# Hybrid trunk kernel: VectorE's program order in the mixing layers rewritten to follow TensorE's, table building cut into pieces, powers of the poles on GpSimd

## Chip, cores and metric

One core of one Trainium2 chip. The time is device microseconds of one execution of the whole program. The kernel before takes 2046.4 us (median of three runs, 2045.75 to 2050.02). Engines: PE is TensorE, DVE is VectorE, ACT is ScalarE, POOL is GpSimd, SP is SyncE, which issues the transfers of the weights.

## What is computed

Two layers on 256 tokens of 1024 numbers, float32. Each layer has a mixing part, cross-attention to a second sequence and a feed-forward part, each on an RMS-normalised copy of `h` and added to `h`. Layer 0 has a dense feed-forward part, layer 1 eight experts of which each token takes two. The change touches the mixing parts and the dense feed-forward part, in which the tables of layer 1 are built. The mixing part, cut from the reference:

```
proj = hn @ w_in[i]
u_conv, u_ssm = proj[..., :c0], proj[..., c0:c1]
g_a, g_b = jnp.split(jax.nn.sigmoid(proj[..., c1:]), 2, axis=-1)
y_a = conv_branch(u_conv, ...)   # GLU, causal conv of 31 taps on 512 channels, LayerNorm, silu, @ w_conv_pw
y_b = ssm_branch(u_ssm, ...)     # 2048 complex states, scan over positions, gelu, GLU through w_ssm_glu
h = h + (g_a * y_a + g_b * y_b) @ w_out[i]
```

## The kernel before

**Weights.** The trunk's weights come in chunks of 1 MB in an order written out by hand (`make_plan`, with `MIX` for the mixing parts). SP loads them into a ring of three buffers (`ring`, L620); it loads chunk n only when chunk n-3 is given back. For exact products every weight is split: ScalarE writes a high half (`w_hi`, L656), VectorE the rest (`w_lo`, L659), and TensorE multiplies three times (L772 to L774, or L775 to L777). The low half gives the ring's buffer back. There are three buffers of halves; the high half of split m waits until TensorE is done with split m-3. The chunks of keys and values (`w_kv`) and the tables of the state space are not split: TensorE reads them in the ring, and its last matmul on one gives the buffer back. `Splitter.upto(name)` makes all halves up to two chunks ahead of a task, and every `result(name)` calls it before it waits for the task; `Splitter.to(m)` makes them up to a number.

**Order.** TensorE follows the plan strictly, through a ring of six PSUM banks. The other engines are programs of their own, in their own written order, with semaphores between them. Nothing is reordered at run time: an instruction that waits holds back all behind it on its engine.

**Tasks of a mixing part**, by the names in the code:
- `hT`: transposes of the normalised input. `cg`, `ca`: gate and value of the convolution's GLU, two tasks each. `us`: the input of the state space, two chunks.
- `memT`, layer 0 only: transposes of the second sequence, for keys and values. `v`, `k`: values and keys, float32 matmuls on unsplit chunks (L808, L828).
- Tables: `ct`, then for q = 0 to 3 `gx` and `kt`. VectorE makes the operands, `x_powers` for `gx` and `c_powers` for `kt` (six products and sums each, L1618 to L1620, and in `c_powers` also two copies into `brep`, L1642); `t_close` finishes `kt`, and GpSimd stores the parts to device memory (`store_tables`), from where they come back as chunks. `matrices` (L1591 to L1607) makes their raw material. `turns` (L561 to L585) makes a table of rotations by doubling, in two calls of half the states each. `powers` (L1554 to L1576 and twelve small operations more) makes the first powers of the poles, 39 instructions on VectorE.
- `inj` injects the input into the states; `states(jh)`, on VectorE, rotates, scans and rotates back, in two halves; `y` multiplies out; ScalarE applies gelu; `to_tokens` and `yT` transpose; `y_low` makes the low half of the result for `zg` and `za`, the two sides of the GLU, each in two parts; `glu` merges them.
- `gt` 0 to 3: gate logits, two chunks each.
- The convolution: 124 instructions on VectorE (`conv_taps`, L541 and L542), strewn between the other work. Then `mean`, `var`, `rs` on TensorE for the LayerNorm, with VectorE's centering (L1881), scaling and swish between them, ScalarE's square and tanh, and `ya` with the last weights. `mT` transposes the merged result, `out` multiplies it.

**Feed-forward part of layer 0** (L1393 to L1412 on ScalarE, L1990 to L2026 on VectorE): eleven blocks b with `fgu` (two chunks), silu on ScalarE, a product into `h1` on VectorE (L1997), transposes `fT` of the block before, and its halves `a_hi` and `a_lo` (L1545); after blocks 4, 8 and 11 the part products with `w_down` (`fdn`). Beside it the tables of layer 1 are built: `matrices(1)` at b = 0, a half of `turns` at b = 1 and 2, `x_powers` and `c_powers` together at b = 3, 5, 7 and 9 (`BUILD_DVE`), `gx` and `kt` on TensorE one block later (`BUILD_PE`).

VectorE's order in layer 0, before:

```
for q in range(4):
    if q > 0:
        t_close(0, q - 1)
    x_powers(0, q)
    c_powers(0, q)
    conv_taps(14 if q < 2 else 8)
t_close(0, 3)
split.upto(("gt", l, 0, 1))
conv_taps(12)
...
states(0)
states(1)
split.upto(("gt", l, 1, 1))
conv_taps(24)
```

## Time and profile before

| | |
|---|---|
| median of three runs | 2046.4 us |
| the profiled execution | 2048.26 us, of which the profile's span is 2046.5 us |
| TensorE busy in the span | 1851.6 us, 90% |
| VectorE, ScalarE, GpSimd busy | 77%, 54%, 3% |
| granted TensorE clock, mean | 0.953 of full speed |
| bytes moved | 501.69 MB, mean 245 GB/s |
| mixing part of layer 0 | up to about 311 us |
| feed-forward part of layer 0 | about 411 to 655 us |
| mixing part of layer 1 | about 655 to 878 us |
| attention of layer 1 and the experts | from about 878 us |

How to read it: the span is the profiled execution from its first to its last instruction. Busy times overlap; what counts is what TensorE waits for, stage by stage. The views give for each instruction its start, its duration, and in square brackets the idle time of its engine before it and what ended it. "DVEq" as releaser is VectorE's queue: a semaphore raised by an instruction that does no other work. Matmul durations overlap (they are pipelined), so stretches are compared by their starts and ends.

### The profile page before, as it was taken

How to read it: one execution, taken by the hardware profiler on the slowest of the kernel's cores; microseconds unless marked ns; L12 is line 12 of the kernel's file. 1: busy time of each engine (PE TensorE's matmuls, PEld its weight loads, DVE VectorE, ACT ScalarE, POOL GpSimd, SP SyncE). 2: the span in 40 equal slices, each digit the busy share in tenths (PEclk: the TensorE clock that was granted, in tenths of full speed). 3: DMA queues.
4: the chain of work that ended last, by engine and by line, in shares of the span. 5: the costliest groups of instructions: out<-in, count | busy, mean ns of one | idle time of the engine just before them, and what ended most of it. 6: DMA issues, size and time to landing. Idle time of an engine off the chain costs nothing.

```text
span 2046.5 us, 27400 instructions
## 1 busy us (share of the span) xinstructions
PE 1851.6 (90%) x8715; PEld 1519.9 (74%) x8715; DVE 1584.1 (77%) x2150; ACT 1109.3 (54%) x1302; POOL 52.9 (3%) x100
## 2 busy tenths in 40 slices
PE   5698588898987996989799999999999999999996
PEld 5467477776776875778688787887878878788785
DVE  5987765587656585664798898988989889898897
ACT  4022244342433112443477776877768778677685
POOL 2010001000000000010100000000000000000000
PEclk9799798998997998989899999999999999999998
DMA  6164444334554455442799999999999999999994
GB/s 200 62 217 153 146 162 134 124 123 158 182 185 134 135 176 176 151 165 85 240 368 352 306 376 302 365 363 306 376 303 369 361 304 374 304 368 355 302 373 168
DMA packets 357717, 501.69 MB, mean 245 GB/s; under 512 B 12361, under 2 KB 292313, under 8 KB 356329
## 3 DMA queue, kind: packets, MB, share of 16 engines
q1 hardware_dynamic: 352928, 486.58, 70.2%
q0 software_dynamic: 3680, 12.62, 1.8%
q10 hardware_dynamic: 1000, 1.27, 0.2%
q8 instruction: 40, 0.66, 0.1%
q14 instruction: 69, 0.56, 0.1%
HBM read 488.89 MB, written 11.53 MB: 245 GB/s over the span
## 4 chain that ended last, share of the span: by engine, by line
PE 67%; DVE 20%; issue 7%; ACT 4%; DMA 1%; DVEq 1%; POOL 0%; ACTq 0%; POOLq 0%; SPq 0%
PE ps L772 17%; PE ps L774 17%; PE ps L773 17%; DVE w_lo L680 4%; PE ps L828 3%; PE ps L808 3%; DVE w_lo L659 3%; ACT w_hi L677 1%; DVE arena L542 1%; PE ps L775 1%; PE ps L776 1%; PE ps L777 1%; PE ps L1144 1%; DMA ring<-in_w_in 1%; PE ps L1090 1%
## 5 line engine op out<-in xcount | busy, mean ns | idle before, releaser
L772 PE MATMUL ps<-w_hi,x_hi 128*128 128x512 f32 x1296 | 526.5, 406 | 65.0 <-DVE w_lo L659 40.5
L774 PE MATMUL ps<-w_hi,x_lo 128*128 128x512 f32 x1296 | 512.6, 396 | 0.0
L773 PE MATMUL ps<-w_lo,x_hi 128*128 128x512 f32 x1296 | 512.0, 395 | 0.0
L680 DVE TENSOR_TENSOR w_lo<-ring,w_hi 128x1024 fp32r<-128x1024 f32 x294 | 345.2, 1227 | 30.0 <-ACT w_hi L677 19.0
L659 DVE TENSOR_TENSOR w_lo<-ring,w_hi 128x2048 fp32r<-128x2048 f32 x97 | 221.3, 2291 | 168.6 <-ACT w_hi L656 165.4
L772 PEld LDWEIGHTS ps<-w_hi,x_hi 128*128 128x128 f32 x1296 | 248.3, 192 | 128.5 <-issue 40.7
L656 ACT ACTIVATE w_hi<-ring 128x2048 fp32r<-128x2048 f32 x97 | 185.7, 1916 | 259.3 <-PE ps L774 210.0
L677 ACT ACTIVATE w_hi<-ring 128x1024 fp32r<-128x1024 f32 x288 | 288.8, 1053 | 21.5 <-PE ps L774 19.0
L772 PE MATMUL ps<-w_hi,a_hi 128*128 128x512 f32 x696 | 277.0, 398 | 17.2 <-DVEq L1510 10.1
L774 PEld LDWEIGHTS ps<-w_hi,x_lo 128*128 128x128 f32 x1296 | 247.7, 191 | 54.4
L773 PEld LDWEIGHTS ps<-w_lo,x_hi 128*128 128x128 f32 x1296 | 248.9, 192 | 50.8 <-issue 1.7
L773 PE MATMUL ps<-w_lo,a_hi 128*128 128x512 f32 x696 | 274.5, 394 | 0.0
L774 PE MATMUL ps<-w_hi,a_lo 128*128 128x512 f32 x696 | 274.1, 394 | 0.0
L680 DVE TENSOR_TENSOR w_lo<-trigT,w_hi 128x1024 fp32r<-128x1024 f32 x192 | 224.3, 1219 | 7.3 <-DVE arena L2147 3.3
L677 ACT ACTIVATE w_hi<-trigT 128x1024 fp32r<-128x1024 f32 x192 | 194.1, 1053 | 14.1 <-PE ps L774 14.1
L772 PEld LDWEIGHTS ps<-w_hi,a_hi 128*128 128x128 f32 x696 | 132.9, 191 | 46.2 <-issue 18.6
L774 PEld LDWEIGHTS ps<-w_hi,a_lo 128*128 128x128 f32 x696 | 132.9, 191 | 28.2
L773 PEld LDWEIGHTS ps<-w_lo,a_hi 128*128 128x128 f32 x696 | 133.1, 191 | 27.3
L680 DVE TENSOR_TENSOR w_lo<-memT,w_hi 128x1024 fp32r<-128x1024 f32 x96 | 113.8, 1220 | 10.2 <-ACT w_hi L677 5.3
L680 DVE TENSOR_TENSOR w_lo<-v,w_hi 128x1024 fp32r<-128x1024 f32 x96 | 113.1, 1220 | 5.6 <-DVE arena L2147 3.1
L1450 ACT ACTIVATE arena<-ps 128x256 f32<-128x256 f32 x112 | 43.2, 385 | 134.0 <-PE ps L774 133.9
L677 ACT ACTIVATE w_hi<-v 128x1024 fp32r<-128x1024 f32 x96 | 97.0, 1053 | 4.7 <-PE ps L774 4.7
(285 smaller groups left out, 2066.0 us busy)
## 6 DMA issues: line engine op xcount, KB each, us to landing
ring<-in_moe_w_gate_up SPq DMA_DIRECT2D x214, 512.0 KB
trigT<-in_moe_w_gate_up SPq DMA_DIRECT2D x112, 512.0 KB
trigT<-in_moe_w_down SPq DMA_DIRECT2D x40, 1024.0 KB
ring<-in_moe_w_down SPq DMA_DIRECT2D x40, 1024.0 KB
memT<-in_moe_w_gate_up SPq DMA_DIRECT2D x64, 512.0 KB
v<-in_moe_w_gate_up SPq DMA_DIRECT2D x64, 512.0 KB
ring<-in_w_in SPq DMA_DIRECT2D x28, 1024.0 KB
ring<-in_ffn_w_gate_up SPq DMA_DIRECT2D x44, 512.0 KB
```

Source lines behind the costliest of these rows:

```text
L542: return E.scalar_tensor_tensor(conv[:, c, :], src, w, conv[:, c, :], ALU.mult, ALU.add)
L656: self.eng.activation(w_hi[:, m % SPLITS, :], ring[:, n % RAW, :], ACT.Copy).then_inc(hi_done, 1)
L659: self.eng.tensor_tensor(w_lo[:, m % SPLITS, :], ring[:, n % RAW, :], w_hi[:, m % SPLITS, :].bitcast(F32), ALU.subtract).then_inc(low_done ...
L677: self.eng.activation(hi, src, ACT.Copy).then_inc(hi_done, 1)
L680: self.eng.tensor_tensor(lo, src, hi.bitcast(F32), ALU.subtract).then_inc(low_done[self.who], 1)
L772: pe.matmul(o, hi, w_h, start=start, stop=False)
L773: pe.matmul(o, hi, w_l, start=False, stop=False)
L774: return pe.matmul(o, lo, w_h, start=False, stop=stop)
L775: pe.matmul(o, w_h, hi, start=start, stop=False)
L808: ins = pe.matmul(os[t], hi[:, kk, tok_], w_h[:, w], start=start, stop=stop)
L828: ins = pe.matmul(oo, w_h[:, w], hi[:, k, :], start=(k == 0), stop=(k == KD - 1))
L1450: nc.scalar.activation(sil[:, b % 4, :], o[:, 0:256], ACT.Silu).then_inc(sil_ready, 1)
```

## The change

- Layer 0, VectorE: `powers` goes to GpSimd, with scratch of its own; the halves of the two `us` chunks are made by `split.to(5)` and `split.to(6)` around `matrices`; `turns` moves behind the last `t_close` and its stores, as one call over all states; low halves are made one at a time at written places (`low`), some inside `states`; the taps are dealt out anew; the low halves of `memT`'s share on VectorE go to ScalarE, and so do the copies into `brep` (`b_copies`).
- `MIX`: in layer 0 `gx` 3 and `kt` 3 come after both last `k` pieces, `gt` 2 before `y`, and `mean`, `var`, `rs` stand between `zg` and `za` further back; in layer 1 `var` and `rs` move ahead of `zg`. VectorE's order follows: in layer 0 `glu(0)` ahead of the LayerNorm, in layer 1 behind it.
- Feed-forward part: VectorE and ScalarE make the halves of the next block, and of one chunk more, before they build. `turns` is cut by lengths over b = 1, 2, 3. `x_powers` stands at b = 4, 6, 8, 10 and `c_powers` at b = 5, 7, 9, 11; `gx` and `kt` for q = 0, 1, 2 at b = 5, 7, 9 on TensorE, and for q = 3 behind `hT` of layer 1, with their copies, `t_close` and stores.
- `brep` now lies where `decay` lies, so `decay` is filled later (`decays`). The functions `center`, `variance`, `scaled`, `swished` hold instructions that stood in line before.

The diff, cut to its core:

```
@@ -116,6 +116,8 @@
     for l in range(L):
         for i in range(4):
             add([("hT", l, i)])
+        if l == 1:
+            tables(3)
         for kind, n0 in (("cg", CW), ("ca", 0)):
             for i in range(2):
                 add([(kind, l, i)], [(("c", "w_in", l, n0 + 256 * i), True, "dve")])
...
             elif kind == "y":
                 add([("y", l, 0)], [(("tab", l, TAB_Q), False, None)])
                 add([("y", l, 1)], [(("tab", l, i), False, None) for i in (TAB_T, TAB_Q + 1)])
-            else:
-                add([("mean", l)])
-        for n in range(2):
-            for kind, n0, low in (("zg", D, "dve"), ("za", 0, "dve")):
-                if n == 0 and kind == "za":
-                    add([("var", l)])
-                add([(kind, l, n, t) for t in range(TT)], [(("a", "w_ssm_glu", l, n0 + BLK * n, 0), True, low)])
-            if n == 0:
-                add([("rs", l)])
-        for n in range(2):
-            add([("ya", l, n, t) for t in range(TT)], [(("a", "w_conv_pw", l, BLK * n, 0), True, "dve")])
+            elif kind in ("zg", "za", "ya"):
+                name, n0 = {"zg": ("w_ssm_glu", D), "za": ("w_ssm_glu", 0), "ya": ("w_conv_pw", 0)}[kind]
+                n = item[1]
+                add([(kind, l, n, t) for t in range(TT)], [(("a", name, l, n0 + BLK * n, 0), True, "dve")])
+            elif kind in ("mean", "var", "rs"):
+                add([(kind, l)])
...
@@ -220,12 +217,13 @@
 
 TAB_G, TAB_T, TAB_Q, TABS = 0, 2, 3, 5
 MIX = ([("us",), ("memT",), ("ct",), ("v", 0), ("gx", 0), ("kt", 0), ("v", 1), ("gx", 1), ("kt", 1), ("k", 0, 0), ("k", 0, 1),
-        ("gx", 2), ("kt", 2), ("k", 1, 0), ("gx", 3), ("kt", 3), ("k", 1, 1), ("gt", 0), ("inj",), ("gt", 1), ("y",),
-        ("gt", 2), ("yT",), ("mean",), ("gt", 3)],
+        ("gx", 2), ("kt", 2), ("k", 1, 0), ("k", 1, 1), ("gx", 3), ("kt", 3), ("gt", 0), ("inj",), ("gt", 1), ("gt", 2), ("y",),
+        ("gt", 3), ("yT",), ("zg", 0), ("za", 0), ("mean",), ("zg", 1), ("var",), ("za", 1), ("rs",), ("ln",),
+        ("ya", 0), ("ya", 1)],
        [("us",), ("v", 0), ("inj",), ("v", 1), ("k", 0, 0), ("k", 0, 1), ("gt", 0), ("y",), ("k", 1, 0), ("k", 1, 1), ("yT",),
-        ("gt", 1), ("mean",), ("gt", 2), ("gt", 3)])
-BUILD_PE = (4, 6, 8, 10)
-BUILD_DVE = (3, 5, 7, 9)
+        ("gt", 1), ("mean",), ("gt", 2), ("var",), ("gt", 3), ("rs",), ("zg", 0), ("ln",), ("za", 0), ("zg", 1), ("za", 1),
+        ("ya", 0), ("ya", 1)])
+BUILD_PE = (5, 7, 9)
 
...
-        brep = hn[:, 1, :].rearrange("p (r j s n) -> p r j s n", r=2, j=JQ, s=LC)
+        brep = decay.rearrange("p j c -> p (j c)").rearrange("p (r j s n) -> p r j s n", r=2, j=JQ, s=LC)
...
-        ttmp = gates[:, 1, 1024:2048].rearrange("p (i n) -> p i n", i=4)
+        ttmp = [tp, arena[:, 8192:10240].rearrange("p (i n) -> p i n", i=4)]
...
-        def turns(V, step, settle, l, j0, count):
+        def turns(V, step, settle, l, lengths):
 
             S = {name: sm[:, k, :] for k, name in enumerate(SMALL)}
-            c, s = (turn[:, r, j0:j0 + count, :] for r in range(2))
-            c4, s4 = (S[n][:, l * ST + j0:l * ST + j0 + count].unsqueeze(2) for n in ("c4", "s4"))
-            step(V.memset(c[:, :, 0:1], 1.0))
-            step(V.memset(s[:, :, 0:1], 0.0))
-            step(V.tensor_copy(c[:, :, 1:2], c4))
-            step(V.tensor_copy(s[:, :, 1:2], s4))
-            settle()
-            n = 2
-            while n < NC:
+            c, s = (turn[:, r, :, :] for r in range(2))
+            c4, s4 = (S[n][:, l * ST:(l + 1) * ST].unsqueeze(2) for n in ("c4", "s4"))
+            for n in lengths:
...
                 need(cq_ready, 1)
+                need(brep_ready, 2)
...
                 transposes([("hT", l, i) for i in range(4)], hn, hn_ready)
+                if l == 1:
+                    x_columns(1, 3)
+                    responses(1, 3)
...
-                        need(memT_act, 4)
-                        need(memT_dve, 2)
+                        need(memT_act, 8)
...
+            def b_copies(l, q):
+                if q > 0:
+                    act.wait_ge(mm_done, AT[("kt", l, q - 1)] + 1)
+                act.wait_ge(bd_ready, l + 1)
+                for r in range(2):
+                    b_ = bd[:, r, JQ * q:JQ * (q + 1)].rearrange("p j q h -> p j (q h)")
+                    nc.scalar.activation(brep[:, r], b_.unsqueeze(2).to_broadcast([P, JQ, LC, 2 * GH]),
+                                         ACT.Copy).then_inc(brep_ready, 1)
...
+                        if b + 1 < FBLK:
+                            split.to(splits_before(TRUNK.bound[("fgu", b + 1, 1)] + 1))
                         if b == 1:
                             c_copies(1)
+                            b_copies(1, 0)
                         if b in BUILD_PE:
-                            x_copies(1, BUILD_PE.index(b))
-                            t_copies(1, BUILD_PE.index(b))
+                            q = BUILD_PE.index(b)
+                            x_copies(1, q)
+                            t_copies(1, q)
+                            b_copies(1, q + 1)
...
-                for r in range(2):
-                    b_ = bd[:, r, JQ * q:JQ * (q + 1)].rearrange("p j q h -> p j (q h)")
-                    steps.by(V.tensor_copy(brep[:, r], b_.unsqueeze(2).to_broadcast([P, JQ, LC, 2 * GH])))
...
+                    t_close(1, 3)
+                    split.upto(("cg", l, 0))
+                else:
+                    split.to(5)
                     matrices(0)
-                    split.upto(("ca", l, 0))
-                    turns(V, steps.by, settle, 0, 0, JH)
-                    split.upto(("ca", l, 1))
+                    split.to(6)
...
+                def decays():
+                    steps.by(V.memset(decay[:, :, 0:1], 0.0))
+                    link(V.tensor_copy(decay[:, :, 1:NC],
+                                       S["mag4"][:, l * ST:(l + 1) * ST].unsqueeze(2).to_broadcast([P, ST, NC - 1])))
+
+                def low(n, c):
+                    split.to(splits_before(TRUNK.bound[("gt", l, n, 1)] - 1 + c))
...
+                def conv_done():
+                    conv_taps(TAPS * CONV_DVE)
+                    dve.wait_ge(conv_step, (l + 1) * TAPS * CONV_DVE)
+                    V.sem_inc(conv_ready, 1)
...
+                if l == 0:
+                    dve.wait_ge(powers_ready, 1)
+                    for q in range(4):
+                        if q > 0:
+                            t_close(0, q - 1)
+                        x_powers(0, q)
+                        c_powers(0, q)
+                        if q < 3:
+                            conv_taps(10)
+                    low(0, 0)
+                    low(0, 1)
+                    t_close(0, 3)
+                    dve.wait_ge(powers_ready, 2)
+                    decays()
+                    dve.wait_ge(gq_stored, 64)
+                    dve.wait_ge(cq_stored, 64)
+                    dve.wait_ge(tq_stored, 64)
+                    turns(V, steps.by, settle, 0, (2, 4, 8, 16, 32))
+                    low(1, 0)
+                    states(0, (1, 1))
+                    low(2, 0)
+                    states(1, (2, 1))
+                    low(3, 0)
+                    conv_taps(20)
+                    low(3, 1)
+                    to_tokens(0)
+                    to_tokens(1)
+                    conv_taps(20)
+                    split.to(splits_before(TRUNK.bound[("zg", l, 0, 1)]))
+                    for i in range(2):
+                        y_low(i)
+                    conv_done()
+                    glu(0)
+                    center()
+                    variance()
+                    scaled()
+                    swished()
+                else:
+                    decays()
+                    conv_taps(34)
+                    dve.wait_ge(gq_stored, 128)
+                    dve.wait_ge(tq_stored, 128)
+                    states(0)
+                    states(1)
+                    low(0, 0)
+                    low(0, 1)
+                    conv_taps(50)
+                    to_tokens(0)
+                    to_tokens(1)
+                    conv_taps(10)
+                    low(1, 0)
+                    conv_taps(4)
+                    low(1, 1)
+                    conv_done()
+                    for i in range(2):
+                        y_low(i)
+                    center()
+                    variance()
+                    scaled()
+                    swished()
+                    glu(0)
                 glu(1)
...
+                        if b - 1 in BUILD_PE:
+                            t_close(1, BUILD_PE.index(b - 1))
...
+                        if b + 1 < FBLK:
+                            split.to(splits_before(TRUNK.bound[("fgu", b + 1, 1)] + 1))
                         if b == 0:
                             matrices(1)
                         elif b == 1:
-                            turns(V, steps.by, settle, 1, 0, JH)
+                            turns(V, steps.by, settle, 1, (2, 4, 8))
                         elif b == 2:
-                            turns(V, steps.by, settle, 1, JH, JH)
-                        elif b in BUILD_DVE:
-                            q = BUILD_DVE.index(b)
-                            if q > 0:
-                                t_close(1, q - 1)
-                            x_powers(1, q)
-                            c_powers(1, q)
-                        elif b == FBLK:
-                            pass
-                    t_close(1, 3)
-
+                            turns(V, steps.by, settle, 1, (16,))
+                        elif b == 3:
+                            turns(V, steps.by, settle, 1, (32,))
+                        elif b % 2 == 0:
+                            x_powers(1, b // 2 - 2)
+                        else:
+                            c_powers(1, b // 2 - 2)
...
+            def powers():
+
+                S = {name: sm[:, k, :] for k, name in enumerate(SMALL)}
+                x, y, z, w = (ptmp[:, k, :] for k in range(4))
+                note(roots_ready, 1)
+                for k, tab in ((1, powc), (LC - 1, powx)):
+                    for r, name in enumerate(("ar", "ai")):
+                        steps.by(GP.tensor_copy(tab[:, r, :, k], S[name]))
+                steps.by(GP.memset(powc[:, 0, :, 0:1], 1.0))
+                steps.by(GP.memset(powc[:, 1, :, 0:1], 0.0))
+                steps.by(GP.tensor_tensor(x, S["ar"], S["ar"], ALU.mult))
+                steps.by(GP.tensor_tensor(y, S["ai"], S["ai"], ALU.mult))
+                steps.by(GP.tensor_tensor(z, S["ar"], S["ai"], ALU.mult))
...
+                GP.sem_inc(powers_ready, 1)
+                link(GP.tensor_tensor(w, S["mag"], S["mag"], ALU.mult))
+                link(GP.tensor_tensor(S["mag4"], w, w, ALU.mult))
+                for c, s in (("c1", "s1"), ("c4", "s4")):
+                    steps.by(GP.tensor_tensor(x, S[c], S[c], ALU.mult))
+                    steps.by(GP.tensor_tensor(y, S[s], S[s], ALU.mult))
+                    steps.by(GP.tensor_tensor(z, S[c], S[s], ALU.mult))
+                    settle()
+                    steps.by(GP.tensor_tensor(S["c4"], x, y, ALU.subtract))
+                    steps.by(GP.tensor_tensor(S["s4"], z, z, ALU.add))
+                    settle()
+                GP.sem_inc(powers_ready, 1)
+
+            powers()
...
+                    store_tables(1, 3)
                 split.upto(("zg", l, 0, 1))
                 note(var_ready, 1)
                 GP.tensor_tensor(tp[:, 2, TT:2 * TT], tp[:, 2, 0:TT], neg_half[:, 0:1].to_broadcast([P, TT]),
@@ -2296,7 +2362,7 @@
                 split.upto(("o", l, 1, 1))
                 h_rms()
                 if l == 0:
-                    for q in range(4):
+                    for q in range(3):
                         store_tables(1, q)
             split.to(len(SPLIT_AT))
```

In the new `powers` 26 GpSimd instructions stand ahead of the first `powers_ready`, 12 ahead of the second. In `states` the argument `between` calls `low` once, behind the scan.

## Rows read from the trace of the kernel before

**Rows 1.** Stretches: length, busy us of PE, PEld, DVE, ACT, POOL; clock, DMA, GB/s.

```profile
0.00:311.00 311.00, 230.93 (x1128) 188.01 (x1129) 233.20 (x515) 92.03 (x111) 17.59 (x38) 0.89 0.46 155
411.00:655.00 244.00, 210.83 (x941) 173.50 (x942) 167.50 (x292) 92.64 (x101) 8.32 (x18) 0.93 0.49 164
655.00:878.00 223.00, 201.21 (x996) 164.12 (x996) 144.68 (x224) 62.24 (x59) 1.18 (x2) 0.93 0.46 156
878.00:2046.50 1168.50, 1118.24 (x5162) 915.71 (x5162) 984.23 (x1055) 820.42 (x968) 16.88 (x27) 0.98 0.92 313
```

**Rows 2.** TensorE's waits, 0 to 311 us: total, times, longest.

```profile
PE ps L772 <- DVE w_lo L659: 36.7, 5, 11.6
PE ps L961 <- DVEq L1874: 11.6, 1, 11.6
```

**Rows 3.** TensorE's waits, 411 to 655 us.

```profile
PE ps L772 <- DVEq L1510: 13.7, 3, 6.3
PE ps L772 <- DVE w_lo L659: 7.4, 2, 5.0
PE ps L1036 <- DVE arena L1997: 3.6, 1, 3.6
```

**Rows 4.** TensorE's waits, 655 to 878 us.

```profile
PE ps L961 <- DVEq L1874: 15.7, 1, 15.7
PE ps L772 <- DVE w_lo L659: 3.5, 1, 3.5
```

**Rows 5.** TensorE's timeline: us, memT, kt 3 and ya of layer 0.

```profile
57.11 0.77 PE L772 MATMUL ps<-w_hi,x_hi 128*128 128x512 f32 x1 [11.57 <-DVE w_lo L659]
...
83.17 3.65 PE L841 MATMUL ps<-ident,v 128*128 128x128 f32 x16 [6.00 <-DVE v L1524]
...
151.48 2.87 PE L886 MATMUL ps<-arena,hn 128*128 128x128 f32 x16 [3.78 <-DVE arena L1620]
...
289.15 0.76 PE L772 MATMUL ps<-w_hi,a_hi 128*128 128x512 f32 x1 [3.54 <-DVE w_lo L659]
```

**Rows 6.** Busy time in eight short stretches, columns as in rows 1.

```profile
40.35:47.92 7.57, 5.20 (x44) 4.99 (x42) 6.47 (x39) 3.10 (x2) 0.00 (x0) 1.00 0.28 111
56.91:66.86 9.95, 7.21 (x24) 5.52 (x24) 9.23 (x60) 0.00 (x0) 0.00 (x0) 0.83 0.33 107
94.49:98.59 4.10, 4.10 (x11) 1.90 (x10) 3.96 (x7) 0.00 (x0) 0.00 (x0) 1.00 0.06 5
178.18:189.59 11.41, 7.45 (x42) 6.12 (x40) 11.41 (x20) 1.92 (x1) 0.00 (x0) 1.00 0.70 270
199.80:210.63 10.83, 10.83 (x97) 10.68 (x95) 10.83 (x26) 2.69 (x4) 0.00 (x0) 1.00 0.30 97
281.20:286.80 5.60, 4.42 (x20) 3.33 (x18) 3.27 (x3) 4.81 (x5) 0.00 (x0) 1.00 0.01 1
436.70:447.95 11.25, 11.20 (x50) 9.26 (x51) 10.04 (x61) 4.94 (x5) 0.00 (x0) 1.00 0.47 157
467.30:481.35 14.05, 14.01 (x50) 11.32 (x51) 13.20 (x19) 2.31 (x2) 0.00 (x0) 0.79 0.42 150
```

**Rows 7.** Timeline of VectorE and GpSimd around 30 us.

```profile
28.67 2.29 DVE L659 TENSOR_TENSOR w_lo<-ring,w_hi 128x2048 fp32r<-128x2048 f32 x1 [0.71 <-ACT w_hi L656]
...
29.76 1.25 POOL L2246 TENSOR_SCALAR mrstd<-mssq 128x1 f32<-128x1 f32 x1 [14.61 <-ACT memT L1284]
```

**Rows 8.** ScalarE's timeline: copies of memT, and a high half behind its transfer.

```profile
85.57 1.80 ACT L1313 ACTIVATE memT<-ps,cols 128x256 f32<-128x256 f32 x4 [42.12 <-PE ps L841]
...
210.42 1.91 ACT L656 ACTIVATE w_hi<-ring 128x2048 fp32r<-128x2048 f32 x1 [4.52 <-DMA ring<-in_w_in]
```

**Rows 9.** VectorE's timeline: the last taps of layer 0.

```profile
232.40 13.54 DVE L542 SCALAR_TENSOR_TENSOR arena<-arena,taps 128x256 f32<-128x256 f32 x34
```

**Rows 10.** Timeline behind a block of the feed-forward part: ScalarE, VectorE.

```profile
523.72 1.91 ACT L656 ACTIVATE w_hi<-ring 128x2048 fp32r<-128x2048 f32 x1
...
523.98 0.69 DVE L1545 TENSOR_TENSOR a_lo<-ps,a_hi 128x512 fp32r<-128x512 f32 x1 [0.22 <-ACT a_hi L1405]
```

More of the change, by code:

```diff
@@ L956, in _ @@
                             end(ins)
-                    else:
+                    elif kind == "mean":
                         o = begin(("mean", l))
@@ L962, in _ @@
                         end(ins)
-                for n in range(2):
-                    token_major([("zg", l, n, t) for t in range(TT)], y_hi, y_lo, CT_,
-                                fresh=y_lo_ready if n == 0 else None)
-                    if n == 0:
+                    elif kind == "var":
                         o = begin(("var", l))
@@ L1308, in _ @@
                     if kind == "memT":
-                        for i in (0, 2):
+                        for i in range(4):
                             o = result(("memT", i))
@@ L1796, in states @@
                     settle()
+                    if between is not None:
+                        low(*between)
                     early, late = slice(0, NC - 1), slice(1, NC)
@@ new lines, in scaled @@
+                def scaled():
+                    n = ("rs", l)
+                    o = result(n)
+                    evac(n, V.tensor_tensor(conv[:, :, :], conv[:, :, :], o[:, 0:T].unsqueeze(1).to_broadcast([P, CT_, T]),
+                                            ALU.mult))
+                    for c in range(CT_):
+                        V.tensor_scalar(conv[:, c, :], conv[:, c, :], cols[:, l, ROW_LG + c:ROW_LG + c + 1],
+                                        cols[:, l, ROW_LB + c:ROW_LB + c + 1], ALU.mult, ALU.add).then_inc(dve_step, 1)
+                        steps.n += 1
+                    dve.wait_ge(dve_step, steps.n)
+                    V.sem_inc(lnz_ready, 1)
@@ L1904, in _ @@
-                V.sem_inc(lnr_ready, 1)
-                n = ("rs", l)
-                o = result(n)
-                evac(n, V.tensor_tensor(conv[:, :, :], conv[:, :, :], o[:, 0:T].unsqueeze(1).to_broadcast([P, CT_, T]),
-                                        ALU.mult))
-                for c in range(CT_):
-                    V.tensor_scalar(conv[:, c, :], conv[:, c, :], cols[:, l, ROW_LG + c:ROW_LG + c + 1],
-                                    cols[:, l, ROW_LB + c:ROW_LB + c + 1], ALU.mult, ALU.add).then_inc(dve_step, 1)
-                    steps.n += 1
@@ L2298, in _ @@
                 if l == 0:
-                    for q in range(4):
+                    for q in range(3):
                         store_tables(1, q)
```

234 lines of the change are left out of this document (97 added, 137 removed).

## The prediction

> **What bounds the kernel now.** First the stages. From 878 us on (experts) TensorE is busy 96% of the stretch and the change touches nothing there [rows 1]. In the three stages it touches, TensorE is idle 80, 33 and 22 us, and VectorE is only 75, 69 and 65% busy [rows 1]: it is rarely short of time, but late at single places. The waits say where. Before 311 us, 36.7 us go to low halves of weights and 11.6 to the last convolution taps ahead of `mean` [rows 2]; in the feed-forward stage 13.7 go to the semaphore of `a_low`, 7.4 to low halves, 3.6 to the last product into `h1` [rows 3]; in layer 1, 15.7 to the taps and 3.5 to a low half [rows 4]. Each such wait costs twice: a block of 48 matmuls with its transposes takes 11.25 us at a granted clock of 1.00, and 14.05 behind a wait of 5 us, at a mean clock of 0.79, that is partly at 1.2 instead of 2.4 GHz [rows 6]. I add 1.5 to 2.8 us, taken as 2, for each wait above 3.5 us.
>
> Times below are on the profiled execution, 2048.3 us; the median of the runs is 1.9 lower, and at the end I take off the same amount there.
>
> **Layer 0, up to the tables.** `powers` leaves VectorE: 7.6 us, the first stretch of [rows 6]. `matrices` and one low half filled the 9.2 us up to 57.11, so `matrices` takes 6.9 [rows 5, 6, 7]. The first low half of `us`, before at 54.8, now starts at about 40.4 and is there before TensorE asks (45.5, which is 57.11 less 11.57): the 11.6 us go. The second follows behind `matrices`, at 53.2; TensorE has used its first chunk by 51.0 (half of 11.25), waits 2 and ends `us` at 58.7. `turns`, twice 9.95 us [rows 6], no longer stands here, so `memT` starts near 58.7 instead of 83.17 [rows 5]: 24.5 us ahead. All eight copies of `memT` on ScalarE take 3.6 (four took 1.80 [rows 8]) and give back 1. The copies into `brep` are two more on ScalarE, half empty here: nothing, unless `kt` asks within 2 us. With ten taps instead of fourteen and both `k` pieces ahead of `kt` 3, its wait of 3.78 and nearly 1 of low clock go [rows 5]. TensorE is 28 us ahead when `gt` 0 starts, at about 134 instead of 162.
>
> **The 26 GpSimd instructions** ahead of the first `powers_ready` start at about 38.3; `x_powers` needs them when `ct` is done, near 66. That allows 1.07 us each. The trace has GpSimd instructions this small only elsewhere, between 0.19 and 1.25 us. The 1.25 one began at 29.76, inside a VectorE subtraction, and ended at 31.01, just behind its end at 30.96 [rows 7]: the two engines shut each other out. Most VectorE instructions here are of 0.2 to 0.4 us, so I take 0.5 us each, ready at 51; and 1.5 us of delay to VectorE's chain, between 0 and 7 (38 instructions of 0.19). The Trainium skill ("SBUF — State Buffer", Who interferes with whom) states an exclusive lock for the whole instruction, and that a VectorE instruction with two SBUF inputs contends with a GpSimd one that reads SBUF. That speaks against this part of the change; the trace's one instance agrees. By that rule at its worst the 7 would be paid, and the sum below would be 5.5 us smaller.
>
> **Layer 0, the lead is spent.** Behind `kt` 3 (134) VectorE needs `t_close` and the stores to land, about 6 (the only wait for a transfer that I list is 4.5 [rows 8]), then all of `turns`. Small steps cost the same for all states as for half, wide ones double; from 9.95 for a half I take 13.2 (between 9.95 and 19.9): 153. It is now on the path, where the stretch ahead of `us` had it before. Then one low half (2.3), `states` twice (11.4 each [rows 6]) with three low halves in and between: 185. `gt` 1 and 2 wait for these one by one. The second chunk of `gt` 2 has its low half at 181, ends at 188, `y` takes 10.8 [rows 6]: 199 instead of 210.6. The lead is 12.
>
> Next, `low(3, 0)` needs a chunk whose buffer the first table of `y` holds until half of `y` is done, 193.4: plus 5.1 to load, 1.9 for the high half [rows 8], 2.3 for the low: 202.7. VectorE waits some 15 us for it from 185, with 84 taps queued behind it and nothing else to do; nobody waits for VectorE until `y` is done, so the idle time costs only later. There: 20 taps at 0.398 [rows 9], a low half, `to_tokens` 2, 20 taps, a low half, `y_low` 1.8: 227. Then 44 taps, 17.5, with `za`'s low half behind them: 247. TensorE, done with `zg` by about 232, waits 15. This replaces the 11.6 ahead of `mean`. Behind it `za` 8, then `mean`, `zg`, `var`, `za`, `rs` 15: 270; scaling 2.8 and tanh 1.1, both estimated from neighbours, swish to `u_lo` 5.6 [rows 6]: `ya` starts at 279.4 instead of 289.15 [rows 5]. Its merging needs one low half less in front, 1.6. **Layer 0: 9.8 + 1.6 - 1.5 = 10 us gained** (0 to 20).
>
> **Feed-forward stage.** With halves ahead of the building, and building in pieces of at most 4.5 us, VectorE keeps up with a block of 11.25: 24.7 us of waits go [rows 3] but for 0.7 behind the last block, and five times 2 for the clock: 34. But `c_powers(1, q)` now stands in the same block as the `kt` that reads it, behind `a_low` and behind a low half. With the block's last matmul at 522.8, `a_low` ends at 524.7, the next high half at 525.6 [rows 10], the low half at 527.9, `c_powers` takes 4.1 [rows 6]: 532.0, 9.2 us behind the block. `kt` could start at 1.3. So TensorE waits 7.9 and loses 2.5 to the clock, at b = 5, 7 and 9: 31 back (21 if the low half fell away, 39 if the high half came late). `gx` and `kt` for q = 3 leave the stage, 3 at full clock (`kt` alone took 2.87 at the lower one [rows 5]). **34 - 31 + 3 = 6 gained** (-2 to 16).
>
> **Layer 1.** The moved `gx` and `kt` stand ahead of `cg`, partly in a stretch that waits anyway: 2 lost. `c_powers(1, 3)` hides behind the squares and the root on ScalarE and GpSimd, which no longer wait for the last `t_close`. Only 16 taps are left at `conv_done`, 6.4 us, ready some 3 us before `gt` 1 ends: the 15.7 go, and the 3.5 ahead of `ya` [rows 4], with 5 of clock: 24. New: `swished` now comes ahead of the low half for the second `zg`. From the end of `rs`: `zg` 5.5, two copies 1.4, tanh 1.1, 5.6 [rows 6], the low half 2.3, sum 15.9; TensorE wants it at 11. A wait of 4.9 and 2 of clock. **24 - 7 - 2 = 15 gained** (10 to 18).
>
> **Sum:** 10 + 6 + 15 = 31. 2048.3 becomes 2017.3, the median 2015.
>
> **Rivals.** (A) `c_powers` is not late, because VectorE runs ahead of TensorE by then. Then 31 more go: 1984. Against: it stands behind `a_low`, which reads a transpose TensorE makes only after the block. Chance 0.05. (B) The lock costs its full 7 us, or the powers come 5 to 10 late: 2021 to 2030. For: one row in two stretched [rows 7]; against: VectorE's short instructions and its own idle time from 59 to 66. 0.13. (C) VectorE has no slack behind `kt` 3, `turns` costs twice 9.95 on the path, and layer 0 ends as before: 2025. 0.10. (D) **Slower:** GpSimd's powers hold up the first `x_powers`. Its result is wanted by TensorE only behind `v` 0, near 80, 10 us after it can be there, so 10 us of lateness are covered and every further one moves all of layer 0. At p us each they are 26p - 27.7 late; the 31 gained are gone at p = 2.64, and at 3 us each the time is 2015 + 40 = 2055. For: the stretched row; against: it stops at 1.25, and the longest VectorE instruction that could stand in the way is 2.3 [rows 7], twice or three times in this stretch. 0.04. (E) The leads are used up by the next thing late in all stages and nothing shows: 2046. VectorE's 69 to 75% speak against. 0.04. The forecast itself: 0.64, with 2002 to 2030 as its own range.
>
> **How the numbers follow.** The range takes in B and C, the bounds of the three terms where they do not all fall to one side, and leaves A, D and E out with a little of the forecast: 1996 to 2036. A measurement of this kernel can tell 0.2%, 4 us, from no change. Faster by more: forecast, A, B and C, 0.92. Within: 0.04. Slower: D and a little, 0.04.
>
> **What would show it.** `us` without a wait of 11 us and `memT` near 59; a wait for VectorE of some 8 us before `kt` at three blocks of the feed-forward part, and no wait there behind L1510; a wait of about 15 before the first `za` of layer 0, VectorE idle ahead of `low(3, 0)`; `mean` of layer 1 without a wait, a new one of 5 before its second `zg`. The prediction is wrong if `kt` does not wait, if `ya` of layer 0 starts later than 289 or before 268, or if GpSimd's powers end after 66.

## The result, and the profile after

The changed kernel takes 1997.0 us (median of four, 1990.9 to 1998.1), beside 2047.6 (median of four) for the kernel before: ratio 0.9746, interval 0.9723 to 0.9769. Forecast were 2015, range 1996 to 2036, worked out on a kernel before of 2046.4. The direction was right; the ratio times 2046.4 is 1994, just below the range, and 20 us below the forecast.

The profiled execution has a span of 1995.3 us instead of 2046.5. Where the 51.2 us went can be read from the starts of the same TensorE work in both timelines:

```
start of                              before    after    ahead by
transposes mT of layer 0               303.8    291.7      12.1
transposes hT of layer 1               654.9    641.4      13.5
transposes mT of layer 1               875.2    844.0      31.2
first matmul of the first expert      1003.2    972.3      30.9
end of the span                       2046.5   1995.3      51.2
```

Layer 0 gained 12 (forecast 10), the feed-forward part 1.5 to 2 (forecast 6), layer 1 nearly 18 (forecast 15). Up to the first expert the lead is the 31 of the prediction's sum. Behind it, where the prediction had put nothing, come another 20.

TensorE's waits after, from 0 to 311 us, answer to [rows 2] (engine, its work, what it waited for, then total, times, longest):

```profile
PE ps L772 <- DVE w_lo L659: 18.5, 7, 4.6
...
PE ps L772 <- DVE a_lo L1817: 8.0, 1, 8.0
...
PE ps L964 <- DVEq L1823: 5.1, 1, 5.1
```

Of the 18.5 us, 2.35 stand ahead of the second chunk of `us`; the other six waits lie between 157 and 215 us, ahead of chunks of `gt` 1 to 3, whose low halves VectorE makes one at a time.

The same view from 380 to 655 us, which answers to [rows 3], and from 641 to 872, which answers to [rows 4]:

```profile
PE ps L887 <- issue: 24.2, 3, 8.2
...
PE ps L772 <- issue: 5.0, 3, 2.5
...
PE ps L772 <- DVEq L1533: 1.0, 1, 1.0
PE ps L1039 <- DVE arena L2012: 0.7, 1, 0.7
...
PE ps L772 <- DVE w_lo L659: 4.4, 1, 4.4
```

L887 is `kt`: three waits of about 8 us. The releaser reads "issue", but the cause stands on VectorE's timeline: the last product of `c_powers` starts at 501.19 and takes 0.69, and `kt` starts at 501.98. The wait for the taps ahead of `mean` in layer 1 is gone; the 4.4 is the new wait ahead of the second `zg`.

TensorE's timeline after, rows that answer to [rows 5] (second chunk of `us`, `memT`, `ya` of layer 0):

```profile
53.88 0.80 PE L772 MATMUL ps<-w_hi,x_hi 128*128 128x512 f32 x1 [2.35 <-DVE w_lo L659]
61.03 1.14 PE L841 MATMUL ps<-ident,v 128*128 128x128 f32 x9
...
277.71 0.79 PE L772 MATMUL ps<-w_hi,a_hi 128*128 128x512 f32 x1 [9.42 <-DVE a_lo L1862]
```

Now the experts. The busy times of the eight experts' stretch hardly differ, but the stretch is 19.1 us longer before. First the row of before, then that of after, columns as in [rows 1]:

```profile
1003.20:2032.00 1028.80, 1011.39 (x4592) 821.49 (x4592) 908.92 (x943) 770.18 (x888) 0.00 (x0) 1.00 0.99 337
```

```profile
972.30:1982.00 1009.70, 1003.60 (x4592) 823.42 (x4592) 908.78 (x944) 770.33 (x888) 0.00 (x0) 1.00 1.01 343
```

What VectorE and TensorE wait for in that stretch, before (two answers; L2134 is the first instruction of the expert loop's body, L680 the low half of an expert's weights), and the queue that loads instructions:

```profile
DVE arena L2134 <- issue: 15.1, 7, 2.9
```

```profile
PE ps L772 <- DVE w_lo L680: 12.2, 12, 2.3
```

```profile
q14 instruction: 69, 0.56, 0.1%
```

VectorE stands still for about 2 us at the head of the loop, seven times in eight rounds, and for nothing that the profile shows; TensorE then waits for low halves, twelve times. After, neither line is there, and the queue has moved less than half:

```profile
q14 instruction: 32, 0.26, 0.0%
```

The queue's packets can also be placed in time. From 1100 to 1900 us, six rounds of the loop before, it moves:

```profile
q14 instruction: 30, 0.25, 0.1%
```

That is five packets in each round, of 8192 bytes each. After, from 1065 to 1900 us, the same view has no line for this queue at all. So before, the loop's own code was loaded again in every round, and after it was not. The code of the loop is the same in both; only VectorE's program ahead of it is 168 instructions shorter (a count in the program, with instructions that only wait or set registers).

### The profile page after: what moved, and what is told of

The parts are those of the page before. It is cut to its first block, busy times and chain, and to the rows that moved or that the text cites. A ratio compares the mean times of both kernels' runs of the same rounds, so it can differ in the third digit from the quotient of the medians.

```text
span 1995.3 us, 27302 instructions
## 1 busy us (share of the span) xinstructions
PE 1837.0 (92%) x8715; PEld 1516.8 (76%) x8715; DVE 1556.9 (78%) x1976; ACT 1119.5 (56%) x1322; POOL 64.8 (3%) x138
## 4 chain that ended last, share of the span: by engine, by line
PE 66%; DVE 19%; issue 9%; ACT 3%; DMA 1%; DVEq 1%; ACTq 0%; POOL 0%; POOLq 0%; SPq 0%
PE ps L772 16%; PE ps L773 16%; PE ps L774 16%; DVE w_lo L680 8%; PE ps L808 3%; PE ps L828 3%; DVE w_lo L659 2%; DVE arena L543 2%; PE ps L1180 1%; PE ps L775 1%; PE ps L776 1%; PE ps L777 1%; PE ps L887 1%; PE ps L1147 1%; PE ps L1024 1%
## 5 line engine op out<-in xcount | busy, mean ns | idle before, releaser
L772 PE MATMUL ps<-w_hi,x_hi 128*128 128x512 f32 x1296 | 521.0, 402 | 26.7 <-DVE w_lo L659 18.5
L680 DVE TENSOR_TENSOR w_lo<-ring,w_hi 128x1024 fp32r<-128x1024 f32 x294 | 344.5, 1226 | 31.5 <-ACT w_hi L677 20.0
L680 DVE TENSOR_TENSOR w_lo<-trigT,w_hi 128x1024 fp32r<-128x1024 f32 x192 | 224.4, 1220 | 7.4 <-DVE arena L2162 3.4
L680 DVE TENSOR_TENSOR w_lo<-memT,w_hi 128x1024 fp32r<-128x1024 f32 x96 | 113.2, 1220 | 7.4 <-ACT w_hi L677 3.0
L680 DVE TENSOR_TENSOR w_lo<-v,w_hi 128x1024 fp32r<-128x1024 f32 x96 | 113.2, 1220 | 5.6 <-DVE arena L2162 3.3
```

The source lines that it names most:

```text
L680: self.eng.tensor_tensor(lo, src, hi.bitcast(F32), ALU.subtract).then_inc(low_done[self.who], 1)
L772: pe.matmul(o, hi, w_h, start=start, stop=False)
```

## Experiments

All are set against 2047 us for the kernel before, run beside them. "Place" is the number of VectorE instructions ahead of its expert loop: 1581 before, 1413 after; in brackets what is left after dividing by 128.

**Is it the loop's place?** To the kernel before, 88 instructions were added that wait for something long reached; to the kernel after, 40.

```
+ for _ in range(176):                 # b_dve88; range(80) in a_dve40
+     dve.wait_ge(late_consts, 1)      # two waits go into one instruction
  split.first_experts(0, 2)
```

> The kernel before, with 88 instructions more (176 waits on a semaphore that has long been reached, two in each) in VectorE's program between the trunk and the expert loop, and nothing else. VectorE's loop then starts at its instruction 1669 instead of 1581, which stands to 128 as the 1413 of the kernel after does. Theory P (place): the 20 us that the experts gained come from where VectorE's loop lies in its program, since 8 KB pieces of instructions were loaded again in each round before and not after. Then an expert takes about 126.0 us instead of 128.6, queue q14 moves about 32 packets instead of 69, VectorE has no idle time at the loop's head, and the kernel takes about 2027 to 2032 us (20 less, up to 5 back for the 88 instructions). Rival S (state): the experts run faster for what the trunk leaves behind (buffers, transfers under way). Then it stays at 2047 to 2052 with 69 packets. Rival A: it is ScalarE's place, same numbers as S here.

2031.6 us, ratio 0.992 (0.990 to 0.994), 33 packets. As theory P says, though some 6 of the gain went back: one wait of TensorE just ahead of the routing is 11.0 us instead of 4.0, as the added instructions stand in front of it.

> The kernel after, with 40 instructions more (80 waits) at the same spot of VectorE's program: its loop starts at 1453, which stands to 128 as the 1581 of the kernel before. Theory P: the reloading comes back, about 128.6 us for each expert, some 69 packets on q14, 2015 to 2020 us. Rivals S and A: 1997 to 2000, 32 packets.

2014.0 us, ratio 0.983 (0.981 to 0.985), 68 packets. The kernel after has the loss of the kernel before:

```profile
PE ps L772 <- DVE w_lo L680: 12.3, 11, 2.5
```

And ScalarE's loop moved from its instruction 609 to 640, as in the kernel after:

```
+ for _ in range(62):
+     act.wait_ge(hi_done, 1)
  split.first_experts()
```

> The kernel before, with 31 instructions more (62 waits) in ScalarE's program ahead of the expert loop, whose loop then starts at its instruction 640, as in the kernel after, instead of 609. Theory P for VectorE and rival S: no change, 2047 to 2051 us, 69 packets. Rival A (ScalarE's place): 2027 to 2030, 32 packets.

2047.8 us, ratio 1.000 (0.999 to 1.001), 69 packets. Not ScalarE's place.

**What is the place worth alone?** The 88 instructions again, in two places where VectorE idles.

```
  conv_taps(24)
+ 44 waiting instructions   # layer 0
  to_tokens(0)
...
+ 44 waiting instructions   # layer 1
  for t in range(TT):
      gather_u(t)
```

> The kernel before with the same 88 instructions more as in b_dve88 (its loop at 1669), but 44 of them where VectorE idles 4.2 us ahead of to_tokens of layer 0 and 44 where it idles 6.0 ahead of the transposes of us in layer 1, so that they cost nothing: what the place of the loop alone is worth. Theory P: 2047 - 20 = 2027, 32 packets on q14. If the place is worth less than the two profiles say: 2030 to 2035.

2025.5 us, ratio 0.9892 (0.9876 to 0.9907), 33 packets: the place alone is worth 21.8 us. The kernel after, run again beside it:

> The kernel after, unchanged, beside the others on their chip, as its four times spread from 1990.9 to 1998.1 and kernels that are the same up to 288 us have shown leads of up to 4 us there. Expected 1991 to 1998.

1994.2 us, ratio 0.9735 (0.9718 to 0.9752). Against b_placed, whose loop lies at a place without reloading as its own does, the rest of the change is worth 31.3 us.

**Which places are bad?** Waiting instructions in the kernel after:

```
+ for _ in range(216):                 # a_pad108; 48 in a_pos29, 152 in a_pos81
+     dve.wait_ge(powers_ready, 1)
  low(3, 0)                            # layer 0, VectorE idles 15.65 us here
```

> The kernel after with 108 instructions more of VectorE that only wait, in its idle time ahead of low(3, 0): the expert loop starts at 1521, 113 to the 128 that an 8 KB piece holds at 64 bytes each. Theory P says only that some places reload in each round and others do not, with 5 (no) and 45 (yes) known. If the loop spans three pieces and a bit when it starts high in one, it reloads here: about 68 packets, 2012 to 2017 us. If not: 32 packets, 1997 to 1999.

> The kernel after with 24 instructions more of VectorE that only wait, in its idle time ahead of low(3, 0) of layer 0: the expert loop starts at 1437, 29 above a multiple of 128. If the border lies just below 45: 32 packets on q14, an expert at 125.8 us, 1994 to 1998. If it lies close above 5: 68 packets, an expert at 128.5, 2014 to 2018.

> The same with 76 such instructions: the loop starts at 1489, 81 above a multiple of 128. Between 45 (reloads) and 113 (does not). If most places reload and few do not: 68 packets, 2014 to 2020. If the other way round: 32 to 34 packets, 1995 to 2003.

```
place               1410  1413  1541  1669  1489  1521 | 1437  1453  1581
left after 128       (2)   (5)   (5)   (5)  (81) (113) | (29)  (45)  (45)
q14, packets          32    32    33    33    33    34 |   68    68    69
reloads               no    no    no    no    no    no |  yes   yes   yes
```

Times: a_pad108 2002.6, a_pos29 2016.6, a_pos81 1992.1, one execution each. Places with the same rest behave alike. The border lies between 5 and 29 on one side, 45 and 81 on the other. a_pad108 is some 5 us slower than its packets explain. Its experts take 125.9 us each (kernel after: 125.7), which is 1 us in all; it is 3 us behind already when layer 1's attention is done (950.7, kernel after 947.6), and the cause stays open.

**The terms of the sum.** First `c_powers` between the two products of the block, where VectorE waits for TensorE:

```
  evac(n, V.tensor_tensor(h1[...], sil[...], ..., ALU.mult), h1_ready)
+ if t == 0 and b in BUILD_PE:
+     c_powers(1, BUILD_PE.index(b))
...
- else:                         # at the end of the block's work
+ elif b not in BUILD_PE:
      c_powers(1, b // 2 - 2)
```

> The kernel after, with c_powers(1, q) for q = 0, 1, 2 (blocks 5, 7, 9 of the feed-forward part) moved from the end of the block's work on VectorE to between its two products into h1, where VectorE waits for TensorE. The three waits of 8.0 to 8.2 us before kt go, and the low clock behind them: the prediction priced them at 31 us with the clock, 10.4 each. Theory: 1997 - 24 to 31 = 1966 to 1973 if the place of VectorE's loop (3 instructions earlier, 1410) still loads nothing again. Rival: the next thing, the low half or a_low, is late by nearly as much once the wait is gone, as the leads ahead are short: under 10 us gained, 1987 or more. Rival: place: at 1410 the loop is loaded again in each round, 20 us are lost: about 1986 to 1993 with some 69 packets.

1981.1 us, ratio 0.9677 (0.9660 to 0.9694): 13 to 16 gained on the kernel after, half of what was expected. The waits are shorter and not gone:

```profile
PE ps L887 <- issue: 10.9, 3, 4.5
```

VectorE's timeline of that run says why:

```profile
486.37 2.29 DVE L659 TENSOR_TENSOR w_lo<-ring,w_hi 128x2048 fp32r<-128x2048 f32 x1
...
489.14 0.69 DVE L1605 TENSOR_TENSOR arena<-arena,powc 128x512 f32<-128x512 f32 x1
...
504.46 2.29 DVE L659 TENSOR_TENSOR w_lo<-ring,w_hi 128x2048 fp32r<-128x2048 f32 x1 [7.44 <-ACT w_hi L656]
```

Up to `kt` (493.32) there is no pause in it: `x_powers`, low half, product (488.58), `c_powers`. The low half stands in front of the product and so of `c_powers`. But VectorE is not full over the whole pair of blocks: after one more low half (494.72) it idles 7.4 us for a high half, and from 472 to 517 us it is busy 31.5 of 45.

**Halves ahead of the building, undone:**

```
- if b + 1 < FBLK:      # on ScalarE and VectorE
-     split.to(splits_before(TRUNK.bound[("fgu", b + 1, 1)] + 1))
```

> The kernel after without the call that makes the next block's halves ahead of the building in the feed-forward part (on VectorE and ScalarE both); they are made when the next block's result is asked for, as in the kernel before. The prediction's step: halves ahead of building are what takes 24.7 us of waits and 10 of clock away, 34; without a low half in front c_powers comes 2.3 earlier, which gives back some 10 of the 31 for kt: 1997 + 24 = 2021. Rival: building in small pieces, not the order, took the waits away, and what is left is c_powers 2.3 earlier each time: 1987 to 1997.

1985.9 us, ratio 0.9697 (0.9680 to 0.9714). Eight to eleven faster, not 24 slower: the prediction's step falls. The rival's time fits; its reason, the small pieces, is left over and not shown, as no run undid them.

```profile
PE ps L887 <- issue: 16.0, 3, 6.1
...
PE ps L772 <- issue: 3.8, 3, 2.5
```

No wait for a low half came back in the feed-forward part, and `kt` waits 8.2 us less.

**Powers back on VectorE,** with the loop kept at a good place (1541):

```
  tt("ki", "t1", "rden", ALU.mult)
+ powers()                      # the function of the kernel before
+ V.sem_inc(powers_ready, 2)    # and no call of powers() on GpSimd
...
+ 90 waiting instructions       # ahead of low(3, 0), layer 0
```

> The kernel after with the powers of the poles back on VectorE, where the kernel before made them (behind ki, ahead of the first low half of us), and 90 instructions that only wait, put where VectorE idles 15.65 us ahead of low(3, 0) of layer 0, so that its expert loop starts at 1541, which stands to 128 as 1413 does (no reloading expected). The prediction's theory: moving the powers is worth the 7.6 us that VectorE spent on them, less 1.5 for the lock, and all of it stands on the path of layer 0's head: 1997 + 6 = 2003, the wait ahead of us is back with some 7 us. Rival (lead spent): layer 0 waits for VectorE later anyway, and part of the 7.6 is absorbed: 1997 to 2000. Rival (lock): GpSimd's powers cost VectorE as much as they saved: 1997.

2000.0 us, ratio 0.9769 (0.9752 to 0.9785): 3 to 6 slower than the kernel after, at the upper end of the rival "lead spent"; the intervals of the two kernels touch, so the size is not firm. TensorE waits 3.35 and 1.74 ahead of the two chunks of `us`, in place of 2.35 once. Of VectorE's timeline, the first low half of `us` with the powers on VectorE, and in the kernel after:

```profile
47.31 2.29 DVE L659 TENSOR_TENSOR w_lo<-ring,w_hi 128x2048 fp32r<-128x2048 f32 x1
```

```profile
42.28 2.30 DVE L659 TENSOR_TENSOR w_lo<-ring,w_hi 128x2048 fp32r<-128x2048 f32 x1 [1.03 <-ACT w_hi L656]
```

Five us lie between the two. Up to the low half before it the two programs are the same, and there the run with the powers on VectorE is 1.2 us ahead (34.99, kernel after 36.18), so 6.2 of the 7.6 us arrive at this point; then ScalarE's high half is the last, for which VectorE idles the 1.03. At `mT` of layer 0 it starts 2.4 to 4.6 us later (294.1, kernel after 291.7 and 289.5).

**Layer 0, taps into VectorE's idle time:**

```
- low(3, 0)
- conv_taps(20)
+ conv_taps(36)
+ low(3, 0)
+ conv_taps(4)
```

> The kernel after with 36 convolution taps of layer 0 made ahead of low(3, 0), where VectorE idles 15.65 us, and 4 behind it in place of 20. Nothing else moves. Theory (VectorE's idle time there comes back as the waits of 8.0 ahead of zg and 5.1 ahead of mean): both shrink, zg's by 6.4 (16 taps of 0.4 less in front) to 1.6 and mean's to nothing; 11.5 and some 2 for the clock: 1984 to 1987. Rival: y_low waits for something other than VectorE (gelu, the transposes yT), so that only the wait of mean goes: 1990 to 1993. Rival: the gain is given back in front of ya, whose chain is paced by VectorE and ScalarE behind rs: 1995 to 1997.

1979.0 us, ratio 0.9668 (0.9652 to 0.9685): 15 to 18 gained, more than the theory had. In the profiles `mT` starts 18.2 us earlier, but 3.6 of these are there before the edit can act (the first chunk of `gt` 3 starts at 201.38, kernel after 204.99), so the edit itself shows some 15, near the 13.5 of the theory. The wait ahead of `mean` is gone, that ahead of `zg` is 5.2 (`y_low`'s line, L1817) and not 1.6: TensorE comes earlier too, as a wait of 1.6 in `gt` 3 has gone. From the start of `zg` to `mT`, kernel after and this one:

```profile
229.65:291.68 62.03, 45.57 (x173) 36.29 (x173) 48.93 (x77) 15.79 (x12) 0.72 (x1) 0.82 0.32 114
```

```profile
220.92:273.50 52.58, 42.48 (x173) 34.34 (x173) 40.92 (x57) 15.80 (x12) 0.73 (x1) 0.85 0.39 133
```

The same 173 recorded matmuls, 9.5 us less. Of these 6.4 were idle time of TensorE, above all the wait of 5.1 ahead of `mean` and one of 1.3 ahead of `var`; the granted clock is 0.85 instead of 0.82, and TensorE's busy time 3.1 less.

**Layer 1, the low half ahead of `swished`:**

```
  scaled()
+ split.to(splits_before(TRUNK.bound[("zg", l, 1, 1)]))
  swished()
```

> The kernel after with the low half for the second zg of layer 1 ahead of swished, where VectorE waits for ScalarE's tanh. The prediction's step: its wait of 4.4 us and 2 of low clock go: 1997 - 6 = 1991. Rival: the u_lo that ya needs, or za's products, come 2.3 later and wait instead: 1994 to 1997.

1988.3 us, ratio 0.9711 (0.9695 to 0.9727): 6 to 9 gained. In its profile the wait of 4.4 is gone and one of 3.9 ahead of the `mT` transposes is there instead of 2.3; from `hT` to `mT` of layer 1 it takes 198.8 us, the kernel after 202.6. So 4 of it are shown in the stage, and the rest is within what these kernels scatter in their common parts. The prediction's step is borne out in kind, its size of 6 is not shown.

**Together:** a_best1 is a_cearly, a_taps and a_l1low in one; a_best2 is that with the edit of a_ffold; a_best3 is a_best2 without the edit of a_cearly.

> The kernel after with the three edits together: c_powers between the two products of h1, 36 taps ahead of low(3, 0), the low half of zg ahead of swished in layer 1. VectorE's expert loop starts at 1410. Theory: they stand in three stages, so their gains add: 16 + 18 + 6 to 9, that is 1954 to 1957. Rival: where one stage ends earlier, the next waits for its weights' transfers or high halves instead: 1960 to 1970.

1964.2 us, ratio 0.9593 (0.9577 to 0.9610). That is inside the rival's range, but the rival's waits hardly show: in layer 0 1.3 us more for low halves than in a_taps, in layer 1 one of 0.2 us for a transfer. Stage by stage the profiles add up: against the kernel after's two, `mT` of layer 0 starts 15 to 17 us earlier, from `hT3` of layer 0 to `hT` of layer 1 it takes 13 to 15 less, and layer 1 takes 3 less. The 6 to 9 of a_l1low were too much to add.

> a_best1 without the halves ahead of the building (as in a_ffold), c_powers still between the products of h1. Theory L (VectorE is loaded to the full in these blocks, what is ahead of c_powers delays it): the low half that stands in front of c_powers goes, the 10.9 us left of the waits before kt go, and 4 to 10 us are gained on the 1964 of a_best1: 1954 to 1960. Rival (the low halves are late in turn, since the building now stands ahead of them): waits for w_lo in the feed-forward part, 1962 to 1972.

1960.3 us, ratio 0.9575 (0.9558 to 0.9593), the fastest of all: 87 us below the kernel before, 34 to 37 below the kernel after. The 4 us between it and a_best1 are not clear of noise, as the two intervals overlap.

> As a_best2, but c_powers at the end of the block as in the kernel after. Three waits of about 5.3 us before kt, as in a_ffold. By theory L: 1996 - 18 (taps) - 7 (layer 1) - 9 (halves behind the building) = 1962, 4 to 8 slower than a_best2. If c_powers early brings nothing once no half stands in front of it: equal to a_best2.

1966.4 us, ratio 0.9615 (0.9599 to 0.9631): 6 slower than a_best2, as expected. Theory L falls all the same: in a_best2 `kt` still waits 10.9 in three times, as in a_best1, because the two low halves that the product's result asks for now stand back to back in front of it (from 469.03, 4.50 us), and behind `kt` VectorE idles 6.7 us. From `hT3` of layer 0 to `hT` of layer 1 the profiles read 248.0 us before, 246.1 and 248.3 after, 234.6 with `c_powers` early, 235.6 with halves behind the building, 232.8 in a_best1, 229.1 in a_best2.

## Why the prediction was right and where it was wrong

**The step that failed** is the first: the experts' stage, 96% busy, "the change touches nothing there". It does not touch the stage's work, but it moves its code. With the loop at 1581 VectorE loads its code again in each round; at 1413 it does not, and that is worth 21.8 us (b_placed), shown in both directions (b_dve88, a_dve40). The rest of the sum meets its number: 31 forecast, 31.3 measured between b_placed and the kernel after. That is in part luck: the feed-forward part gave 4 us less than forecast and the two mixing parts 5 more, and within the parts steps missed too, as told below. Both signs of it could be read before: the waits of 15.1 and 12.2, and 69 packets of instructions. I had looked at the busy share of a stage and not at its waits.

The Trainium skill (Runtime: NRT & Kernel Launch, Instruction fetch mechanics) states that most engines keep 512 instructions, in two blocks of 256, load ahead in sequence, and that a taken branch whose target is no longer there costs a fetch. The runs agree that going back in a loop can cost a fetch, and differ in the size of the pieces: VectorE's body has 292 instructions, below 512 at every place, yet 3 of 9 places reload, and places that differ by 128 behave alike. q14's packets are of 8 KB (0.26 MB in 32). The Trainium skill (Vector Engine (DVE) Microarchitecture Reference, Instruction fetch and dispatch) gives 64 bytes an instruction, which makes 128 in a packet, the period seen; on that size the measurement decides. A body of 292 touches three pieces of 128 or, from 35 places in 128, four. If those are the bad ones, between 64 and 82 instructions stand ahead that my count lacks; the nine places allow that, and no run tests it. Why a bad round moves five packets is open as well.

**Layer 0** (10, measured 12). `us` waits 2.35 once, `memT` starts at 61.0 (58.7), `turns` takes 13.4 us (13.2) and ends at 154.7 (153), so rival C is out; VectorE idles 15.65 us ahead of `low(3, 0)` (15), `ya` starts at 277.7 (279.4). Missed: the wait of 15 ahead of the first `za`. `y_low` asks for its result through a call that first makes the halves due, `za`'s among them, so two halves stand in front of `y_low`, not one: `zg` waits 8.0, and `mean` 5.1, in place of 15. Nearly the same time, at other places.

**Powers on GpSimd.** Taken 0.5 us each and ready at 51, with 1.5 us for the lock. Most of the 26 took 0.15 to 0.4, and they were ready at about 46.4. One was stretched, in GpSimd's timeline:

```profile
42.51 2.17 POOL L2322 TENSOR_TENSOR ptmp<-powc 128x32 f32<-128x32 f32 x1
```

It began inside the low half of 42.28 above and ended at 44.68, just behind its end at 44.58. The Trainium skill (SBUF — State Buffer, Who interferes with whom) states an exclusive lock of the pair, and the trace agrees: here GpSimd paid, 1.9 us, and nobody waited. VectorE's eight products beside GpSimd (39.24) took 2.01 us; the same eight in the kernel before, with GpSimd quiet, 1.77. With the one ahead of them (0.25 for 0.18) the lock cost VectorE some 0.3 us in this chain, not 1.5. Rivals B and D are out.

**Feed-forward part** (6, measured 2, and nothing in a second execution of the kernel after, which took 248.3 us here). The waits for `kt` at three blocks came, 24.2 in all for 3 times 7.9. The size that was off is the 34 that the new order was to bring: of the 24.7 us of waits 6.7 are left (5.0 in three with the releaser "issue", 1.0 and 0.7), not 0.7. And the reason was wrong: that halves go ahead of the building takes no wait away. Without it no wait for a low half comes back, and `kt` waits 8 us less (a_ffold). That leaves the small pieces, which no run undid. Rival A's mechanism, `c_powers` in time, was to be worth 31. Made between the two products, it brings 13 to 16: 10.9 us of the waits stay, since low halves stand in front of the product and VectorE's own idle time of 7.4 us comes only behind `kt`. An order that puts them behind `c_powers` was not tried.

**Layer 1** (15, measured 17.6). `mean` without a wait; 4.43 ahead of the second `zg`, forecast 4.9.

**The clock.** I took 2 us for each long wait. In a_taps two waits (5.1 and 1.3 us) are gone from the stretch between `zg` and `mT`, and with them 3.1 us of TensorE's busy time for the same matmuls. That is near the 2 us taken for a long wait, with something for the short one.

## What to carry to other kernels

Read the waits of a stage that a change does not touch as well: a loop at the end of a long straight program depends on how many instructions stand before it, and a few dozen that do nothing, placed in idle time, tell in one run what that is worth (here 22 us of 2047, more than most of the hand-made edits). Before a part's gain is credited to an edit, compare against a version whose loop lies at an equally good place. On a strictly ordered engine, fill a known idle time with work that will be late later (a_taps), and count what a call does first: asking for a result can pull other work in front of it.

## What was not expected of the hardware

A loop's code can be loaded again in each round on one engine, at 1.6 to 3.1 us of standstill each (before, a_dve40, a_pos29), though the body has 292 instructions; the idle time is shown without a releaser ("issue"), and the packets of the instruction queue are the sign that went with it in every run (68 or 69 against 32 to 34, five more in each round). Of nine places three did it.

Kernels that do the same up to some point differ there by up to 4 us (start of `mT` of layer 0 in the kernel after: 291.7 and 289.5, with the layer 1 edit 287.5). A gain below that needs several executions, not one profile.
